# Gate blocks lead the second projection run, a signal of its own for the norm scale, merge inputs loaded in the stage before, and one ScalarE copy between two exponentials

### Which function is being tuned?

```python
h = rms_norm(x, g_pre)
zs, zg_r, q, k, v, qi, ki, wi, zg_a, m_r, m_a = split(h @ w_in)   # zs is token-shifted: xs = zs + (prev - zs) * mu
y_r = rwkv7(xs) * silu(zg_r)                       # chunked scan, norm per head with scale lnx_g
y_a = attend(q, top_k(index_scores(qi, ki, wi)), kv) * silu(zg_a)
merged = sigmoid(m_r) * (y_r @ w_out_rwkv) + sigmoid(m_a) * (y_a @ w_out_dsa)
x = x + rms_norm(merged @ w_out, g_post)
x = x + (p @ w_ple) * sigmoid(x @ w_ple_gate)
```

### Which lines change?

Four edits. In the front two gate blocks (10 pieces, not token-shifted) are moved ahead of the 13 shifted ones. In RWKV, `set_up` no longer includes the load and scaling of `lnx_g`, which get the signal `g_scaled`; and ScalarE's copy of the second power stands after the first of three exponentials instead of after the three exponentials and two more copies. In the merge, `y_in` and `m_in` of the first group have their own room and are loaded by SyncE in RWKV's round NT - 2; GpSimd no longer issues these two loads, ScalarE and TensorE wait for `first_in` instead, and the loads of `w_out` no longer wait.

```diff
@@ front: order of the second run of projections
-B_BLOCKS = tuple(range(0, Z_K)) + tuple(range(Z_GA, NB))
+B_BLOCKS = (Z_GR, Z_GR + 1) + tuple(range(0, Z_GR)) + tuple(range(Z_GR + 2, Z_K)) + tuple(range(Z_GA, NB))
-E_SHIFT, N_SHIFT = NA * CG, 13 * CG
+E_SHIFT, N_SHIFT = (NA + 2) * CG, 13 * CG
...
-                    if i % KD == KD - 1 and i // KD < N_SHIFT:
-                        shift(i // KD)
+                    if i % KD == KD - 1 and is_shift(NA * CG + i // KD):
+                        shift(NA * CG + i // KD - E_SHIFT)
@@ stage_rwkv, SyncE: in the round n = NT - 2, and at the end
+                if n == NT - 2:
+                    sp.wait_ge(stored, 32)
+                    weights.load_first(sp, z_t, y_t)
...
+            sp.wait_ge(weights.first_in, 32)
@@ stage_rwkv, GpSimd, scale_y
+                if e == 0:
+                    pool.wait_ge(g_scaled, 1)
@@ stage_rwkv, ScalarE: exps is cut in two
-            def exps(m):
+            def grow_exp(m):
...
                 act.activation(e_in[:, :, :, 1:C + 1], chunked(cum[:, :, :]), ACT.Exp, scale=decay_half()).then_inc(e_ok, 1)
+
+            def other_exps(m):
                 act.activation(e_neg[:, :, :], cum[:, :, :], ACT.Exp, scale=-decay_half()).then_inc(e_ok, 1)
...
                 if features:
-                    exps(n + 2)
+                    grow_exp(n + 2)
+                if inverse:
+                    take_square(n + 1, 1)
+                if features:
+                    other_exps(n + 2)
                     spread_norms(n + 2)
                     take_values(n + 2)
                 if inverse:
-                    take_square(n + 1, 1)
                     take_keys(n + 1)
@@ stage_rwkv, VectorE set-up
-            dve.wait_ge(g_in, 64)
-            chain.mark(dve.tensor_scalar(g_tok[:, :, :], g_tok[:, :, :], 0.5, None, ALU.mult))
             chain.catch_up()
             dve.sem_inc(set_up, 1)
+            dve.wait_ge(g_in, 64)
+            dve.tensor_scalar(g_tok[:, :, :], g_tok[:, :, :], 0.5, None, ALU.mult).then_inc(g_scaled, 1)
@@ MergeWeights
+        self.y_first = self.room("y_first", [P, 2, 4, 2 * P])
+        self.m_first = self.room("m_first", [P, 2, 2 * P])
...
+    def load_first(self, eng, z_t, y_t):
+
+        w = slice(0, 2 * P)
+        eng.dma_start(self.y_first[:, :, :, :].rearrange("p a j c -> p (a j) c"), y_t.rearrange("a j p c -> p (a j) c")[:, :, w]).then_inc(self.first_in, 16)
+        eng.dma_start(self.m_first[:, :, :], z_t[Z_MR:Z_MR + 16].rearrange("(a j) p c -> p j a c", a=2)[:, 0, :, 1:1 + 2 * P])\
+            .then_inc(self.first_in, 16)
@@ stage_merge
-        y_in = [s.sb(f"y_in{i}", [P, 2, 4, W]) for i in range(2)]
-        m_in = [s.sb(f"m_in{i}", [P, 2, W]) for i in range(2)]
+        y_in = [weights.y_first, s.sb("y_in1", [P, 2, 4, W])]
+        m_in = [weights.m_first, s.sb("m_in1", [P, 2, W])]
...
         def _(sp):
-            sp.wait_ge(y_ld[0], 16)
-            sp.wait_ge(m_ld[1], 16)
             for c in range(0, KD, 2):
                 sp.dma_start(wo[:, c:c + 2, :], weights.rows("w_out")[:, c:c + 2, :]).then_inc(wo_in, 16)
...
-                    pe.wait_ge(y_ld[g % 2], 16 * (g // 2) + 16)
+                    if g == 0:
+                        pe.wait_ge(weights.first_in, 32)
+                    else:
+                        pe.wait_ge(y_ld[g % 2], 16 * (g // 2) + 16 * (g % 2))
```

More of the change, by code:

```diff
@@ L1109, in stage_rwkv @@
         xx, zz, qy, oo = (s.ps(n, [P, 2, 512]) for n in ("xx", "zz", "qy", "oo"))
-        set_up, loaded, g_in, zeroed, step = (s.sem(n) for n in ("set_up", "loaded", "g_in", "zeroed", "step"))
+        set_up, loaded, g_in, g_scaled, zeroed, step = (s.sem(n) for n in ("set_up", "loaded", "g_in", "g_scaled", "zeroed", "step"))
         x_in, v_in, zg_in = s.sems("x_in", 3), s.sems("v_in", 3), s.sems("zg_in", 2)
@@ L2002, in __init__ @@
         self.g_post = self.room("g_post_all", [P, D])
-        self.in_sbuf = nc.alloc_semaphore("weights_in_sbuf")
+        self.y_first = self.room("y_first", [P, 2, 4, 2 * P])
+        self.m_first = self.room("m_first", [P, 2, 2 * P])
+        self.in_sbuf, self.first_in = nc.alloc_semaphore("weights_in_sbuf"), nc.alloc_semaphore("first_in")
         self.PIECES = 36
@@ L2156, in _ @@
                     pool.wait_ge(branched, KD * (g - 1) + sum(gg < g - 1 for gg, _ in NORM_AT))
-                pool.dma_start(y_in[g % 2][:, :, :, 0:m].rearrange("p a j c -> p (a j) c"), y_rows[:, :, c0:c0 + m]).then_inc(y_ld[g % 2], 16)
+                if g:
+                    pool.dma_start(y_in[g % 2][:, :, :, 0:m].rearrange("p a j c -> p (a j) c"), y_rows[:, :, c0:c0 + m]).then_inc(y_ld[g % 2], 16)
                 if SAMPLE in tiles:
@@ L2163, in _ @@
                     e = KD * g + d
+                    if e == 0:
+                        continue
                     if e >= 2:
@@ L2261, in gates @@
                                        z_s[:, Z_MR + 8 * a + d, :, 1:5], ACT.Tanh, scale=0.5).then_inc(m_th, 1)
-                act.wait_ge(m_ld[e % 2], 16 * (e // 2) + 16)
+                if e == 0:
+                    act.wait_ge(weights.first_in, 32)
+                else:
+                    act.wait_ge(m_ld[e % 2], 16 * ((e + 1) // 2))
                 act.activation(m_in[e % 2][:, :, 0:m], m_in[e % 2][:, :, 0:m], ACT.Tanh, scale=0.5).then_inc(m_th, 1)
```

### Where does the old version spend its time?

One profiled execution on the slowest core, in us unless ns is written; L12 is line 12 of the kernel. 1 busy time (PEld: TensorE's weight loads), 2 busy tenths in 40 slices (PEclk: granted clock), 3 DMA queues, 4 the chain that ended last, 5 costly groups with the idle time before them and its releaser, 6 DMA issues. The chain is left out here.

```text
span 3445.9 us, 66254 instructions
## 1 busy us (share of the span) xinstructions
PE 3157.1 (92%) x25784; PEld 1908.6 (55%) x25784; DVE 2157.7 (63%) x4294; ACT 1084.2 (31%) x2248; POOL 610.0 (18%) x830
## 2 busy tenths in 40 slices
PE   8989999999999999959999965888876999999998
PEld 4543445555555555536666644777775555555553
DVE  2016889999999999938766654677662444432221
ACT  4135663110000000025555522566552211111211
POOL 3343233300000000021101132344442000000000
PEclk9999999999999999969999976899997999999999
DMA  5222111111121111233111164122214311121110
GB/s 161 72 71 81 33 42 53 55 60 55 56 63 55 58 55 58 43 93 87 47 37 38 30 208 142 47 68 67 64 31 153 106 52 54 64 78 58 49 40 25
DMA packets 222585, 233.43 MB, mean 68 GB/s; under 512 B 43625, under 2 KB 197796, under 8 KB 221780
## 3 DMA queue, kind: packets, MB, share of 16 engines
q1 hardware_dynamic: 154728, 109.96, 11.9%
q0 software_dynamic: 23696, 59.79, 6.0%
q10 hardware_dynamic: 43868, 59.62, 5.0%
HBM read 158.64 MB, written 70.62 MB: 67 GB/s over the span
## 5 line engine op out<-in xcount | busy, mean ns | idle before, releaser
L453 PE MATMUL fro_acc<-h_t,fro_w 128*128 128x416 f32 x3280 | 1176.8, 517 | 0.0
L453 PEld LDWEIGHTS fro_acc<-h_t,fro_w 128*128 128x128 f32 x3280 | 615.6, 190 | 544.3 <-issue 542.8
L774 DVE TENSOR_SCALAR_CACHE_REDUCE fro_work<-scores,fro_real 128x384 uint8<-128x384 f32 (+6 forms) x462 | 656.2, 1474 | 2.1
L590 ACT ACTIVATE fro_out<-fro_acc 128x416 f32<-128x416 f32 (+3 forms) x165 | 84.2, 510 | 647.9 <-PE fro_acc L453 565.4
L3151 DVE CUSTOM_DVE_ANT_0 att_seen<-att_ps,scores 128x512 f32<-128x512 f32 (+3 forms) x320 | 181.4, 608 | 100.2 <-PE att_ps L3037 100.1
L2215 PE MATMUL mrg_po<-mrg_wo,mrg_mrg 128*128 128x512 f32 (+1 forms) x544 | 238.0, 596 | 5.3 <-DVE mrg_mrg L2320 5.3
L2247 PE MATMUL mrg_pg<-mrg_wg,mrg_x_t 128*128 128x512 f32 (+1 forms) x544 | 236.3, 592 | 0.0
L740 DVE SCALAR_TENSOR_TENSOR scores<-fro_work,w_idx,scores 128x512 f32<-128x512 f32 (+3 forms) x280 | 217.0, 775 | 30.4 <-DVE scores L740 1.4
L3121 ACT ACTIVATE att_seen<-att_seen,att_shift 128x128 f32<-128x128 f32 (+15 forms) x128 | 152.6, 1195 | 83.6 <-DVE att_shift L3159 83.6
L2215 PEld LDWEIGHTS mrg_po<-mrg_wo,mrg_mrg 128*128 128x128 f32 (+1 forms) x544 | 101.2, 187 | 139.2 <-issue 133.5
L651 ACT ACTIVATE fro_work<-fro_wk 128x512 f32<-128x512 f32 (+3 forms) x320 | 152.1, 540 | 81.7 <-PE fro_wk L526 52.8
(11 more groups left out here) (451 smaller groups left out, 4584.5 us busy)
## 6 DMA issues: line engine op xcount, KB each, us to landing
z_t<-fro_out ACTq DMA_DIRECT2D x128, 208.0 KB
fro_w<-in_w_in SPq DMA_DIRECT2D x41, 512.0 KB, 4.2
mrg_m_in<-z_t POOLq DMA_DIRECT2D x56, 256.0 KB, 3.5
scores<-in_cache_kv POOLq DMA_DIRECT2D x108, 128.0 KB, 3.1
z_t<-fro_shifted ACTq DMA_DIRECT2D x52, 208.0 KB, 3.1
scores<-in_x_prompt SPq DMA_DIRECT2D x16, 512.0 KB, 8.3
rwk_xs<-z_t SPq DMA_DIRECT2D x64, 128.0 KB, 2.5
mrg_x<-in_x_prompt SPq DMA_DIRECT2D x16, 512.0 KB, 3.6
```

The costliest lines, as they stand in the source:

```text
L453: last = pe.matmul(acc[e % 2][:, 0:CW], w[block_no % 3][:, kk, :], h_t[:, kk, CW * g:CW * g + CW], start=(kk == 0), stop=(kk == KD - 1))
L774: chain.mark(dve.tensor_scalar(junk[b % 2][:, 0:n], scores[:, c:c + n], realf[:, b:b + 1], None, op, ALU.add, accum_out=count[:, b:b + 1]))
```

### How fast was the old version?

| | |
|---|---|
| time, median of 3 runs | 3467.58 us |
| the profiled execution's own time | 3447.54 us |
| its span | 3445.9 us |
| granted TensorE clock, mean | 0.957 |
| busy: TensorE, VectorE, ScalarE, GpSimd | 3157.1, 2157.7, 1084.2, 610.0 us |
| last projection matmul of the front starts | 1476.0 us |
| last threshold count of VectorE in the front | 1346.3 us |
| first instruction of the RWKV stage | 2114.48 us |
| first branch matmul of the merge | 2636.22 us |
| first matmul with `w_out` | 2678.06 us |

### What happened to the run time?

New time over old: 0.9865, so faster.

The kernel after the change takes 3415.18 us (median of four runs, 3412.45 to 3419.89) beside 3465.02 us of the kernel before in the same session (3460.68 to 3467.72): 0.9865 of its time, with a 95% interval of 0.9848 to 0.9881. The forecast was 3443 us, between 3432 and 3453.

The account below looks back on a forecast made before the run. TensorE was taken to bound the front and the merge, chains between engines the RWKV stage. The terms 10 + 3 + 4 + 7 = 24 us gave 3443 us, 8 times in 10 between 3432 and 3453 us.

Parts of the forecast that it names:

- Front: In the front, ScalarE's page copy stops waiting; the last page's transposes start near 208.6 instead of 218.97 us: 10 us.
- RWKV, start: At the RWKV stage's opening, ScalarE can begin near 2121 us, when the tile's own loads land, instead of 2124.21: 3 us.
- RWKV, rounds: In each RWKV round, the second power's earlier copy gains only the 0.3 us of ScalarE's idling: 4 us in all.
- Merge: In the merge, the first matmul starts at 2629.71 instead of 2636.22 us; 6.5 to 7 us last, counted as 7.
- The rival: RWKV: moved copy blocks ScalarE, 2 us in 16 rounds; merge: gate loads slow by 7; about 3487 us (slower: 0.02).

### Why was the prediction wrong?

The forecast was 3443 us and the kernel takes 3415.18 us: the direction was right and each of the four places gained, but two of the four terms were mis-sized low and one high. The main cause of the outcome is a pair: the two gate blocks ahead of the shifted ones (put back alone, they cost 16.7 us, or 21 by the ratios to the kernel before) and ScalarE's copy of the second power between two exponentials (put back alone, it costs 15.6 us, or 17 by the ratios). With both put back, the kernel takes 3454.66 us beside 3456.6 us of the kernel before, no change within the interval.

**Front, forecast 10 us, measured 16.7.** The term was that ScalarE's page copy no longer waits behind a shifted piece and the last page's transposes start 10 us earlier. That part came nearly as put: they start at 210.16 instead of 218.97 us, 8.8 us; the last loads took 3.5 us to land where 2.5 had been put in. The step that failed is the one from there on, where nothing more was added: what was missed is the next stretch of the same GpSimd queue. There the issues of the key stores stood behind the same kind of shifted piece, VectorE's next key copy waited for them (6.30 us at 250.47 in the kernel before), and TensorE for VectorE; that stretch is 7.7 us shorter, 47.8 us before and 40.1 after. With only one gate block ahead the stretch of the pages keeps its gain (33.3 us, 41.1 before and 32.3 after), the stretch of the key stores loses all of its own (49.6 us), and the kernel takes 3426.33 us. The prediction had followed the wait on one engine to one consumer and stopped there, while the cause, a queue that serves three kinds of work in order, had a second consumer further on.

The Trainium skill, TensorE: Matmul & The Clock Gate (the table at its head), has the queue of GpSimd as strictly first in, first out; the trace agrees, with key tiles that VectorE had finished by 244.2 us and whose stores are issued from 247.74 us on, behind two mixing operations.

**RWKV, start, forecast 3 us.** From the stage's first instruction to the first activation it is 6.63 instead of 9.73 us, 3.1 us in the trace. It was not undone alone; with the order and the copy both put back, it and the early loads of the merge together leave 2 us of time.

**RWKV, rounds, forecast 4 us, measured 15.6: the step that failed.** The prediction read one round, in which ScalarE waits 0.27 us for the third square of the inverse, and took 0.3 us a round as all that there was. For a round that runs like that one, this is about right: from ScalarE's first copy of a square to its fourth the best rounds go from 10.9 to 10.7 us, some 3 us in fifteen rounds. But 11 of the 15 rounds of the kernel before were over 0.3 us longer than the best ones, and lost 15.9 us in sum; after, 3 of 15 are, and the loss is 1.8. (With the copy put back alone: 9 of 15 and 13.5 us.) So between the kernel with the copy put back and the full change that stretch goes from 176.4 to 162.6 us in the sum over the rounds, and four fifths of this lie in the rounds that were not looked at. All fifteen rounds take 425.4, 427.2 and 428.0 us in the three traces with the copy in its old place and 410.4 to 416.8 in the four with it moved.

What makes them long: TensorE had idled some 2.5 us ahead of the third square, the granted clock was 0.50 during it (1.2 of 2.4 GHz), and its 64 matmuls took up to 1.93 us instead of 1.10. With the copy moved the idle stretches are 0.8 to 1.3 us ahead of the third square and 1.3 to 1.6 ahead of the fourth in nearly all rounds, and the third square has the time of two exponentials and two copies more to hide in. That the pace of TensorE after idling is what cost there was tested by putting four unread matmuls in the gap, with the copy left in its old place: the loss fell from 13.5 to 4.5 us and the time by 6.2 us (3 by the ratios, whose intervals overlap), to 3424.57 us. But the rest of the round grew by 0.49 us in the mean, and over the fifteen rounds the trace is only 1.4 us shorter. So the slow pace is shown as what made that stretch long, and not that curing it alone saves time; why the moved copy saves it without losing it again elsewhere is open.

The Trainium skill, TensorE: Matmul & The Clock Gate, What's actually happening, holds that the throttled state is the default and activity lifts it. By that rule matmuls that nobody reads can raise the pace; the traces agree, weakly for the four: the granted clock over the fifteen rounds is 0.93 with four of them, 0.96 with eight and 0.92 without.

**Merge, forecast 7 us, measured 1.4 (4 by the ratios).** The term was that the first branch matmul starts at the stage's opening and that 6.5 to 7 us of it last. It does start there, but against the kernel with the early loads undone only 4.3 us came between the end of the last inverse and that matmul; 2.8 us were lost in the last step of the last inverse (7.51 instead of 4.69 us), where TensorE stops for 2.67 us some 4 us behind the issue of the 1.25 MB, and 1.2 us in the chain of the gates, which now load beside the weights from the start. The prediction's sentence that the gate loads are "only shifted" was the step that failed there, and the effect of the load on the round that it is put in was not thought of.

That chain in the kernel after, where a gate's load decides:

```profile
2629.18 0.63 ACT L2290 ACTIVATE m_first<-m_first 128x512 f32<-128x512 f32 x1 [8.74 <-DMA m_first<-z_t]
...
2631.10 3.78 PE L2206 MATMUL mrg_br<-y_first,wr 128*128 128x256 f32 x8 [5.65 <-DVE mrg_mrg L2347]
```

**The rival** was that the copy put forward would block ScalarE on TensorE's square in every round, 2 us each. It doesn't: in the trace of the full change the second copy waits for no square in any round (at 2394.99 us, for one, it starts without an idle moment), and the kernel without the move is slower.

**The range** of 21 us was too narrow because it rested on the trace's one execution: each term was a saving in one place of it, and none allowed for a second place of the same wait or for rounds that differ. The parts undone singly add up to 33.7 us of 49.8 by the times, but to 42 of 47 by the ratios (21 + 17 + 4; 0.0135 x 3465), and 3 us of the norm scale's own signal, by the trace, are to be added: what seems to be missing is mostly that the kernel before took 3465.0 us beside the full change and 3460.4 beside the parts undone, and 2 us by the ratios are left without an owner.

### What carries over to other kernels?

Where a wait is traced to an engine's queue, list all the kinds of work in that queue and ask for each who waits for it: the first consumer is 8.8 us here, the second 7.7. In a pipelined loop, read every round and not one: the best round showed 0.2 us to win, the sum over the rounds 13 to 17. An early load is not free because its buffer and its engine are: look at which chain runs while it moves.

### What did the runs show of the hardware?

- The same 64 matmuls (32 x 32 weights, 64 columns) took 1.10 us at a granted clock of 1.00 and 1.93 us at 0.50, the latter after 2.5 us of idling; not always, though: with the copy put back nine rounds of fifteen were long and six were not, and one third square took 1.09 us after an idle time of 2.51.
- Work that nobody reads cost nothing where it fitted its gap: with four float32 matmuls of 256 columns in each round the kernel took 6.2 us less (3 by the ratios, intervals overlapping, and 1.4 in the rounds of the trace); eight of them, 3.72 us in a gap of 2.5, added 10.7.
- TensorE stopped for 2.67 us in the middle of a group of independent matmuls, 4 us after a load of 1.25 MB had been issued and as its transfer at 367 GB/s ended. That its instructions came late is a reading of the place, not a test. The page counts TensorE's instructions at 25784 matmuls and as many weight loads, and the queue "q8 instruction" moved 3.34 MB in 204 packets. The Trainium skill, Runtime: NRT & Kernel Launch, Instruction fetch mechanics, has the engines' instructions streamed by their own DMA queue in blocks of 16 KiB, 256 instructions, mostly hidden; 2 x 25784 instructions are by that 202 blocks, an estimate from the page that agrees with the 204 packets. If the reading is right, this place is one where it was not hidden.
- A kernel can spread by 20 us from run to run (3444 to 3464 us in ten runs with order and copy put back) while another one, the full change, stayed within 7 (3412.45 to 3419.89 us) in four.
